# Five row buffers for u and five for v from tile 3's third head, and three buffers for the dense stream

## The diff under test

`N4`, the item from which the used-up blocks serve as buffers, goes from 28 to 26. From there the u rows use five buffers in place of four, and the v rows five in place of four. The dense stream, which had three buffers for its first 18 blocks and five after that, has three throughout. The two buffers that it gives up are `r1[:, 0:1024]`, now a u buffer, and `r2[:, 1024:2048]`, now a v buffer. Between items 24 and 26 nothing changes: three buffers each.

```diff
-N4 = 28
+N4 = 26
...
     for s in range(NROW):
...
         elif s < N4 * TOPK:
             c = (s - N1 * TOPK) % 3
         else:
-            c = (0, 1, 2, 6)[s % 4]
+            c = (0, 1, 2, 6, 7)[s % 5]
...
     for z in range(2 * HK):
-        c = z % 3 if z < HK + (N4 - 1 - N1) * TOPK else z % 4
+        c = z % 3 if z < HK + (N4 - 1 - N1) * TOPK else z % 5
...
     for a in range(NKEY):
-        c = a % 3 if a < 18 else (0, 1, 2, 3, 4)[(a - 18) % 5]
+        c = a % 3
...
-        d_prev.append(last[c] if last[c] is not None else (15 if c >= 3 else None))
+        d_prev.append(last[c])
...
-        u_row = [...4 of r3...] + row[0:2] + [r1[:, 1024:2048]]
-        v_row = [modb[:, GM, :], r3[:, 4096:5120], r3[:, 5120:6144], r2[:, 0:1024]]
-        d_row = row + [r1[:, 0:1024], r2[:, 1024:2048]]
+        u_row = [...4 of r3...] + row[0:2] + [r1[:, 1024:2048], r1[:, 0:1024]]
+        v_row = [modb[:, GM, :], r3[:, 4096:5120], r3[:, 5120:6144], r2[:, 0:1024], r2[:, 1024:2048]]
+        d_row = row
...
-                    m = misc[n >= N4]
+                    m = misc[n >= 28]
```

More of the change, by code:

```diff
@@ L82, in slots @@
 def slots():
-    u_slot, u_nth, u_prev, used, last = [], [], [], [0] * 7, [None] * 7
+    u_slot, u_nth, u_prev, used, last = [], [], [], [0] * 8, [None] * 8
     for s in range(NROW):
@@ L105, in value_slots @@
 def value_slots():
-    v_slot, v_nth, v_prev, used, last = [], [], [], [0] * 4, [None] * 4
+    v_slot, v_nth, v_prev, used, last = [], [], [], [0] * 5, [None] * 5
     for z in range(2 * HK):
-        c = z % 3 if z < HK + (N4 - 1 - N1) * TOPK else z % 4
+        c = z % 3 if z < HK + (N4 - 1 - N1) * TOPK else z % 5
         v_slot.append(c)
@@ L121, in dense_slots @@
 def dense_slots():
-    d_slot, d_nth, d_prev, used, last = [], [], [], [0] * 5, [None] * 5
+    d_slot, d_nth, d_prev, used, last = [], [], [], [0] * 3, [None] * 3
     for a in range(NKEY):
-        c = a % 3 if a < 18 else (0, 1, 2, 3, 4)[(a - 18) % 5]
+        c = a % 3
         d_slot.append(c)
         d_nth.append(used[c])
-        d_prev.append(last[c] if last[c] is not None else (15 if c >= 3 else None))
+        d_prev.append(last[c])
         used[c] += 1
@@ L242, in build @@
         ab1 = [m.rearrange("p (s q n) -> p s q n", s=2, q=4) for m in row]
-        u_row = [r3[:, 1024 * i:1024 * (i + 1)] for i in range(4)] + row[0:2] + [r1[:, 1024:2048]]
-        v_row = [modb[:, GM, :], r3[:, 4096:5120], r3[:, 5120:6144], r2[:, 0:1024]]
-        d_row = row + [r1[:, 0:1024], r2[:, 1024:2048]]
+        u_row = [r3[:, 1024 * i:1024 * (i + 1)] for i in range(4)] + row[0:2] + [r1[:, 1024:2048], r1[:, 0:1024]]
+        v_row = [modb[:, GM, :], r3[:, 4096:5120], r3[:, 5120:6144], r2[:, 0:1024], r2[:, 1024:2048]]
+        d_row = row
         w_sp = [r2[:, :].rearrange("p (a t) -> p a t", a=NKEY), r1[:, :].rearrange("p (a t) -> p a t", a=NKEY)]
@@ L333, in build @@
         atT_ok = sem("atT_ok")
-        u_in = [sem(f"u_in{i}") for i in range(7)]
-        v_in = [sem(f"v_in{i}") for i in range(4)]
-        d_in = [sem(f"d_in{i}") for i in range(5)]
+        u_in = [sem(f"u_in{i}") for i in range(8)]
+        v_in = [sem(f"v_in{i}") for i in range(5)]
+        d_in = [sem(f"d_in{i}") for i in range(3)]
         u_free = sem("u_free")
@@ L1530, in other_choose @@
                     t, h = ORDER[n]
-                    onehot = misc[n >= N4]
+                    onehot = misc[n >= 28]
                     dve.tensor_scalar(poshl[:, :, 0], pos[:], 4, None, ALU.logical_shift_right)
```

## What the kernel has to compute

```python
def peer_ffn(h, w_query, sub_keys, u_tab, v_tab):
    ...
        top_s, pos = lax.top_k(cand_s, PEER_TOPK)
        idx = jnp.take_along_axis(cand_i, pos, axis=-1)
        g = jax.nn.softmax(top_s, axis=-1).astype(xt.dtype)
        act = jax.nn.gelu(jnp.einsum('thkd,td->thk', u_tab[idx], xt), approximate=False)
        return jnp.einsum('thk,thkd->td', g * act, v_tab[idx])
```

## Where the time went without the edit

| what | value |
|---|---|
| median of 3 runs | 3480.03 us (3474.24 to 3483.56) |
| the profiled execution's own time | 3479.97 us |
| its span | 3478.2 us |
| PE, DVE, POOL busy | 2583.6, 2477.8, 1833.8 us |
| dense matmuls (L1049) | 506.2 + 400.8 us |
| u rows' dot products (L1477) | 933.1 + 303.7 us |
| POOL's idle time before gathers, released by DVE L1609 (largest part) | 219.5 + 73.5 us |

### Its profile

The page is one execution under the profiler, slowest core; times in us unless marked ns, Lnnn a source line. Parts: engine busy times, 40 slices in busy tenths (PEclk is TensorE's granted clock), DMA queues, the critical chain, the costliest instruction groups (busy, mean ns, idle before and its releaser), DMA issues.

```text
span 3478.2 us, 27051 instructions
## 1 busy us (share of the span) xinstructions
PE 2583.6 (74%) x7540; PEld 1305.7 (38%) x7540; DVE 2477.8 (71%) x5327; ACT 881.5 (25%) x2090; POOL 1833.8 (53%) x1659
## 2 busy tenths in 40 slices
PE   8999998375554565799998595665655465899993
PEld 3546774132222233544443342222222224444441
DVE  3564447978888877766766548778899877666767
ACT  2003342011136564500000211111156656100000
POOL 0001114778777775344544116878777872445453
PEclk9999999788887787799999798898887797999996
DMA  8662016899999997699999347999999995999997
GB/s 307 242 242 97 1 37 242 320 333 335 354 342 343 337 353 271 230 380 383 401 400 391 132 142 269 332 337 343 348 344 356 331 355 165 342 392 391 398 407 286
DMA packets 295942, 1044.13 MB, mean 300 GB/s; under 512 B 30336, under 2 KB 30720, under 8 KB 295424
## 3 DMA queue, kind: packets, MB, share of 16 engines
q0 software_dynamic: 231744, 847.35, 66.3%
q1 hardware_dynamic: 64064, 195.21, 14.6%
HBM read 1040.34 MB, written 2.10 MB: 300 GB/s over the span
## 4 chain that ended last, share of the span: by engine, by line
DMA 26%; POOL 25%; PE 23%; DVE 14%; issue 11%; ACT 1%; SPq 0%; DVEq 0%; ACTq 0%; POOLq 0%
POOL r L613 17%; DMA r<-peer_v,idx 14%; DMA r<-peer_u,idx 10%; POOL modb L613 8%; DVE r L1477 4%; PE ps L823 3%; PE ps L978 2%; PE ps L755 2%; PE ps L765 2%; PE ps L845 2%; PE ps L998 2%; DVE ps L1609 2%; PE ps L773 2%; PE ps L908 2%; DMA modb<-peer_v,idx 2%
## 5 line engine op out<-in xcount | busy, mean ns | idle before, releaser
L613 POOL DMA_INDIRECT r<-peer_u,idx x772 | 868.6, 1125 | 669.7 <-DVE r L1477 322.6
L1477 DVE CUSTOM_DVE_ANT_0 r<-r 128x1024 f32<-128x1024 f32 x772 | 933.1, 1224 | 327.2 <-DMA r<-peer_u,idx 321.0
L978 PE MATMUL ps<-r 128*128 128x512 f32 x680 | 400.9, 721 | 285.1 <-DMA r<-peer_v,idx 250.5
L613 POOL DMA_INDIRECT r<-peer_v,idx x354 | 412.1, 1164 | 301.7 <-DVE ps L1609 219.5
L1049 PE MATMUL ps<-r 128*128 128x512 f32 x1152 | 506.2, 594 | 8.9 <-DMA r<-peer_v 8.8
L1049 PE MATMUL ps<-modb,r 128*128 128x512 f32 x896 | 400.8, 599 | 10.3 <-DMA modb<-peer_v 9.8
L978 PE MATMUL ps<-modb,r 128*128 128x512 f32 x344 | 210.2, 743 | 247.9 <-DMA modb<-peer_v,idx 226.5
L1477 DVE CUSTOM_DVE_ANT_0 modb<-modb,r 128x1024 f32<-128x1024 f32 x252 | 303.7, 1224 | 77.0 <-DMA modb<-peer_u,idx 74.8
L613 POOL DMA_INDIRECT modb<-peer_u,idx x252 | 296.6, 1177 | 101.7 <-issue 73.5
L1049 PEld LDWEIGHTS ps<-r 128*128 128x128 f32 x1152 | 219.1, 191 | 287.4 <-issue 272.0
L1609 DVE SCALAR_TENSOR_TENSOR ps<-r,ps 128x1024 f32<-128x1024 f32 x182 | 234.5, 1289 | 128.6 <-DMA r<-peer_v,idx 124.6
(11 more groups left out here) (196 smaller groups left out, 3402.7 us busy)
## 6 DMA issues: line engine op xcount, KB each, us to landing
r<-peer_v SPq DMA_DIRECT2D x144, 512.0 KB, 6.9
modb<-peer_v SPq DMA_DIRECT2D x112, 512.0 KB, 6.8
r<-w_mod POOLq DMA_DIRECT2D x20, 2048.0 KB, 8.5
r<-w_query SPq DMA_DIRECT2D x8, 2048.0 KB, 10.6
r<-peer_u,idx POOLq DMA_INDIRECT x772, 6.2
r<-w_qkv SPq DMA_DIRECT2D x6, 2048.0 KB, 11.3
r<-w_mod SPq DMA_DIRECT2D x4, 2048.0 KB, 16.1
r<-bias_in SPq DMA_DIRECT2D x3, 2048.0 KB, 11.0
```

The lines of the kernel that those rows point to most:

```text
L613: pool.indirect_dma_start(out=dst, out_offset=None, in_=table, in_offset=bass.IndirectOffsetOnAxis(ap=idx[:, t, col:col + 1], axis=0)).the ...
L978: ins = pe.matmul(ps[:, half, :], diag[:, z % 4, :], v_row[c][:, half * BIG:(half + 1) * BIG], start=(z == 0), stop=(z == HK - 1), skip_gr ...
L1477: dve.tensor_tensor_reduce(u_row[c], u_row[c], hx[t], 1.0, 0.0, ALU.mult, ALU.add, out).then_inc(u_free, 1)
```

## Expected

TensorE and DMA were taken as full where the change acts, with VectorE's take-up, which needs the whole dense stream, ending each layer. Terms +14 -1 -8 gave about +5 us, shaded to +3: 3483 us, range 3466 to 3503.

## Timing with the edit

Change in run time: +0.68%.

| | before | after |
|---|---|---|
| median, runs of this comparison | 3477.14 us (3474.15 to 3483.56, 4 runs) | 3504.11 us (3490.1 to 3507.62, 4 runs) |
| ratio, 95% interval | 1 | 1.0068 (1.0035 to 1.0101) |
| span of the profiled execution | 3478.2 us | 3488.3 us |
| first dense matmul to take-up, layer 0 / layer 1 | 463.3 / 458.7 us | 480.6 / 463.6 us |
| take-up to the end of tile 3's rows, layer 0 / layer 1 | 31.8 / 31.6 us | 28.1 / 28.8 us |

The kernel is slower by 0.35 to 1.0%. The profiled execution after was the fastest of its four, so its span shows less of the loss than the medians do. The last two lines of the table ("take-up" is the moment at which VectorE begins to take up the results of the dense stream, L1613) are differences of instruction starts in the two traces.

What follows compares the result with a forecast made beforehand.

Steps and rivals of the forecast that it cites:

- three buffers would slow the dense stream: Dense stream in both layers: kept at three buffers, 3.54 us a block in layer 1 and 3.62 in layer 0, against 3.43.
- the price of layer 1: Layer 1's dense stream: 110 blocks at three buffers cost 12 us more; take-up at 3431 or 3432 us instead of 3433.
- The slack: Between the dense stream's end and VectorE's take-up of tiles 1 and 2: some 7 us in layer 0, 13.5 in layer 1.
- "21 us" of growth and +14 at the take-up: Layer 0's dense stream: 110 blocks at three buffers cost 21 us more; take-up at about 1927 us instead of 1913.
- The tail: Tile 3's last 16 value rows, each layer: five buffers take an estimated 23 us instead of 26.8, 4 us saved.
- The earlier start moves little: Rows' added buffers start from the third head instead of the fifth: moves little while the DMA is full.
- The rows' arrival should be a few us earlier, but then waits: Row gathers before the take-up: rows arrive a few us earlier, then wait for the dense stream.
- Shading the sum down: Whole kernel: about +5 us lowered to +3, since the dense stream gets its full pace back once the rows pause.

## Review

### Why the prediction was right in direction and too small in size

The forecast was 3 us more than the kernel before, with a range up to 3503 us. The measured median of 3504 us lies just above that range, and a change within 0.3% had been held for more likely (0.47) than a slowdown beyond it (0.34).

**The main cause.** The loss comes from cutting the dense stream from five buffers to three. With that cut alone the kernel took 0.84% more time (0.58 to 1.10%); with the dense stream back at five buffers from block 27 on and everything else of the change kept, it took 0.23% less (0.48% less to 0.01% more) than the kernel before. The stream became slower (3.61 us a block) than TensorE (3.43 us), and since VectorE can't take up tiles 1 and 2 before the stream has ended, it stood for 30.5 us in layer 0 and 13.9 us in layer 1.

**That three buffers would slow the dense stream, from 3.43 to about 3.54 or 3.62 us a block: right, and the lower figure too low.** Layer 1's issues between 3062.4 and 3398.9 us before were 99, so 3.43 us a block; those between 3062.7 and 3398.3 us after were 94, so 3.61. Those lines, before and then after, in the view of the dense issues from 3060 to 3400 us (the last line is the landing time):

```profile
L539 SPq DMA_DIRECT2D r<-peer_v x59: 327/328/328, 3069.3 to 3398.9; - x59
L539 SPq DMA_DIRECT2D modb<-peer_v x40: 327/328/328, 3062.4 to 3392.0; - x40
DMA to landing us min/median/max: 4.2/6.8/8.3
```

```profile
L539 SPq DMA_DIRECT2D modb<-peer_v x63: 327/328/328, 3062.7 to 3398.3; - x63
L539 SPq DMA_DIRECT2D r<-peer_v x31: 327/328/328, 3069.9 to 3394.9; - x31
DMA to landing us min/median/max: 6.6/6.8/8.1
```

A block lands in 6.8 us and is used for 3.43 us, together 10.2 us; three buffers allow 3.41 us a block only if issue and every landing are perfect. The measured turn of 3 x 3.61 = 10.8 us is 0.6 us more than that sum; the issue and blocks that land late are the likely parts, which no run separates. So a three-buffer stream here has no reserve at all.

**The failed step: the price of layer 1, "12 us more", taken as 1 us less at the take-up.** The prediction read the three-buffer pace off the stream's first 15 blocks, 53.05 us. Those blocks ran faster than the rest: in the changed kernel too, layer 1's blocks issued from 2988.9 to 3041.2 us came at 3.48 us each and the later ones at 3.61. Why is not shown. The DMA engines were not always full there (329 and 336 GB/s in the two windows from 3010 to 3030 us before), but in layer 0 the first blocks came at 3.62 us beside windows of 347 and 324 GB/s. Over all 128 blocks layer 1's stream grew by 18.3 us (2974.2 to 3419.4 before, 2982.3 to 3445.8 after), and the take-up came 4.9 us later, counted from the first dense matmul, and not 1 us earlier. The slack, the 13.5 us from the end of the stream to the take-up, was read rightly; it was the stream's growth that was undersized by 6 us.

**Layer 0, "21 us" of growth and +14 at the take-up: near, but two errors offset each other.** The stream grew by 23.6 us and the take-up came 17.3 us later, as the slack there was some 7 us. The growth has two parts. SyncE's queue in layer 0 also loads 2 MB of `w_fno` after block 110, which takes 22 us to land, and TensorE stands beside it: 8.2 us with five buffers, 13.6 us with three. The prediction did not have this. The longer stop makes some 5 or 6 us; the rest, about 18 us by this difference, is the slower pace, as much as in layer 1 and less than the 21 us forecast. With this load moved behind the last block the changed kernel's layer 0 took 464.0 us to the take-up in place of 480.6, and the whole kernel 0.13% less than before (0.40% less to 0.13% more). But that takes away the whole stop, of which the kernel before had 8.2 us too, so it shows what the load costs at three buffers and not that the slower pace costs nothing.

**The tail, "4 us saved in each layer": right.** With five buffers for the v rows the part from the take-up to the last row fell from 31.8 to 28.1 us and from 31.6 to 28.8 us, 6.5 us in all against the 8 predicted; it stayed at 31.8 and 31.0 us where only the dense part was changed.

**"The earlier start moves little", two heads earlier: right.** With the five buffers starting at item 28 as before, the kernel still took 0.59% more (0.33 to 0.86%), and the two layers' stretches from the first dense matmul to the last row 14.2 us more, against 15.7 with the earlier start. GpSimd's wait of 21.8 us at item 26 for dense block 16 is real and off the path: the rows were early anyway.

**"The rows' arrival should be a few us earlier, but then waits": right, with larger numbers.** VectorE reached the take-up 13 us earlier in layer 0 and 9 us earlier in layer 1, counted from the first dense matmul. From 3040 to 3400 us 186 gathers were issued where it had been 167, with seven dense blocks fewer and 405 GB/s in place of 397; the time so won came back as waiting.

The sum thus came to +15.7 us in the trace where the prediction had +5, shaded to +3. The median moved by 27 us and the ratio says 24, with an interval from 12 to 35 us; how much of the difference to 15.7 is the kernel and how much the spread between executions, which was 17 us among the four after, the runs don't settle. Shading the sum down moved it the wrong way. The stream does regain its pace once the rows pause (in layer 0 TensorE was busy without a gap from 1900 to 1920 us), but what that gave back is already in the 15.7 us.

### What to carry to other kernels

Before taking buffers from a stream, multiply: landing time plus time in use, divided by the number of buffers, must lie clearly below the consumer's pace, and other loads in the same queue must fit into what is left. Here (6.8 + 3.43) / 3 = 3.41 us, the consumer's pace itself, while (6.8 + 3.43) / 5 = 2.05 us leaves room. Price such a cut from more than the stream's first blocks (in layer 1 they gave 3.54 us, where the rest ran at 3.61), and look at who waits for its end: rows that come 13 us early are worth nothing if the next step needs both.

### What the runs showed of the hardware

The landing time of the dense blocks did not depend on how many row gathers were in flight. In layer 1 from 3060 to 3400 us the median was 6.8 us with four and with five row buffers each, while the gathers' own landing rose from 10.0 us (four buffers, dense at three) to 14.3 us (five). Both kinds share the same DMA engines, which moved 394 and 409 GB/s over that stretch. Extra gathers thus lengthened their own queue and not the other one. The Trainium skill says in "DMA: Bandwidth & Descriptors", section on queues, rings and completion order, that an engine takes turns between the queues that have work, a packet at a time; the two medians agree with that.

Within one queue it was the other way: in the changed kernel's layer 0 the three dense blocks issued behind the 2 MB load took 18.6 to 21.4 us to land, where 8.1 us was the longest in layer 1.

A stop of TensorE cost more than its length. In the kernel after it stood still for 13.57 us up to 1864.7 us. The granted clock was 0.57 in the window from 1860 to 1870 us, which holds the end of the stop and the first matmuls behind it, and 1.00 again from 1870 us; so they ran at half clock (1.2 GHz of 2.4) for a part of the time, and 16 matmuls took 9.04 us where they otherwise took 7.03. The shorter stop of the kernel before, 8.21 us, cost as much: the 16 matmuls behind it took 9.23 us. The windows of the kernel after:

```profile
1850.00:1860.00 10.00, 1.15 (x3) 0.19 (x1) 6.19 (x7) 0.00 (x0) 7.87 (x8) 0.75 1.03 401
1860.00:1870.00 10.00, 5.28 (x8) 2.42 (x9) 5.21 (x8) 0.00 (x0) 3.83 (x5) 0.57 1.03 410
1870.00:1880.00 10.00, 10.00 (x24) 4.27 (x23) 7.53 (x10) 0.00 (x0) 5.47 (x4) 1.00 1.03 409
```

The many short waits of the three-buffer stream in layer 1, 0.7 us on average, left the clock at 1.00 in every window of 10 us from 3060 to 3440 us.
